# Permuting the contraction order of the expert and router weights, with the normalised rows stored in permuted columns

**Trace summary.** How to read it: one execution, slowest core, us unless ns; L and a number is a source line. 1 busy time by engine, 2 the same in 40 slices (tenths; PEclk the granted TensorE clock), 3 DMA queues, 4 the chain that set the end, 5 groups by cost and what they waited for, 6 DMA issues and landing times. The chain is left out here.

```text
span 1996.9 us, 26921 instructions
## 1 busy us (share of the span) xinstructions
PE 1804.3 (90%) x8987; PEld 1482.5 (74%) x8988; DVE 1181.1 (59%) x2015; ACT 854.9 (43%) x1520; POOL 855.0 (43%) x887
## 2 busy tenths in 40 slices
PE   2999999997999999999995999965999999999970
PEld 2777878764777777777784788854999988888960
DVE  4687889956766766666645555553444444444434
ACT  3535454326777677667684132311222222222214
POOL 0132314103888888888892111122243434434330
PEclk9999999996999999999996999977999999999995
DMA  7656555530000000000006344415899998999948
GB/s 282 197 164 185 172 163 165 147 95 0 6 9 6 9 9 6 11 7 6 11 11 218 105 157 141 143 43 189 278 268 276 279 276 270 278 276 274 272 91 336
DMA packets 216176, 291.05 MB, mean 146 GB/s; under 512 B 24373, under 2 KB 172048, under 8 KB 215834
## 3 DMA queue, kind: packets, MB, share of 16 engines
q1 hardware_dynamic: 193498, 220.60, 33.3%
q0 software_dynamic: 20224, 69.22, 13.9%
q10 hardware_dynamic: 2368, 0.17, 0.1%
HBM read 229.13 MB, written 60.82 MB: 145 GB/s over the span
## 5 line engine op out<-in xcount | busy, mean ns | idle before, releaser
L1212 POOL TENSOR_TENSOR plo<-KR,phi 128x512 fp32r<-128x512 f32 (+1 forms) x320 | 352.3, 1118 | 44.8 <-ACT KR L1171 44.6
L1020 DVE TENSOR_REDUCE cmax<-tbank 128x1 f32<-128x512 f32 (+2 forms) x320 | 193.4, 605 | 106.4 <-PE tbank L835 101.2
L1170 ACT ACTIVATE phi<-tbank 128x512 fp32r<-128x512 f32 (+1 forms) x320 | 170.7, 533 | 141.6 <-PE tbank L884 137.1
L387 PE MATMUL pbank<-hhi,wslhi 128*128 128x512 f32 x512 | 207.9, 406 | 6.7 <-DVE wsllo L440 6.7
L1946 DVE TENSOR_SCALAR xTe<-ebank,modcol 128x256 f32<-128x256 f32 (+1 forms) x128 | 53.7, 472 | 258.9 <-PE ebank L1864 137.6
L387 PE MATMUL pbank<-hhi,wsllo 128*128 128x512 f32 x512 | 201.9, 394 | 0.0
L387 PE MATMUL pbank<-hlo,wslhi 128*128 128x512 f32 x512 | 201.9, 394 | 0.0
L331 POOL DMA_DIRECT2D wmod<-in_w_ada x64 | 48.4, 757 | 305.2 <-DVE macc L519 295.2
L1886 PE MATMUL ebank<-xTe,wg 128*128 128x192 f32 x1024 | 171.8, 326 | 3.1 <-DVE ahi L1974 1.8
L1886 PEld LDWEIGHTS ebank<-xTe,wg 128*128 128x128 f32 x1024 | 167.9, 190 | 7.9 <-DVE ahi L1974 2.1
L1886 PE MATMUL ebank<-xTe,wu 128*128 128x192 f32 x1024 | 171.6, 326 | 0.0
(11 more groups left out here) (283 smaller groups left out, 3976.8 us busy)
## 6 DMA issues: line engine op xcount, KB each, us to landing
wg<-in_w_exp_gate SPq DMA_DIRECT2D x32, 1024.0 KB, 5.9
wu<-in_w_exp_up SPq DMA_DIRECT2D x32, 1024.0 KB, 9.0
wd<-in_w_exp_down SPq DMA_DIRECT2D x32, 1024.0 KB, 7.6
wraw<-in_w_in SPq DMA_DIRECT2D x60, 512.0 KB, 4.2
wmod<-in_w_ada POOLq DMA_DIRECT2D x64, 256.0 KB, 3.4
xt<-in_x SPq DMA_DIRECT2D x4, 2048.0 KB, 12.7
wada<-in_w_ada SPq DMA_DIRECT2D x4, 2048.0 KB, 18.7
mixed<-mix_dram SPq DMA_DIRECT2D x16, 512.0 KB, 4.3
```

The source lines that it names most:

```text
L387: ins = pe.matmul(out, w[:, S % 3, k], h[:, n % 2, k], start=k == 0 and j == 0, stop=k == KD - 1 and j == 2)
L1020: W(ve.tensor_reduce(cmax[:, i % 2, n:n + 1], plain[:, chunk % 2, 0:w], AX.X, ALU.max), plain_read)
L1170: A(act.activation(step_of(phi, m), scores[:, m % 2, j * P:512], ACT.Exp), phi_done)
L1212: po.tensor_tensor(step_of(plo, m), step_of(probs, m), step_of(phi, m).bitcast(F32), ALU.subtract).then_inc(plo_done, 1)
```

**Starting point.**

- median time of 3 runs: 2000.89 us (1994.81 to 2002.94)
- span of the profiled execution: 1996.9 us
- TensorE busy: 1804.3 us, 90%
- VectorE busy: 1181.1 us, 59%
- ScalarE busy: 854.9 us, 43%
- queue of the loads from SyncE: 193498 packets, 220.60 MB

**Task.**

```python
h2 = rms_norm(x, norm2_g) * (1.0 + sc2) + sh2          # (2048, 1024), modulated
g_logits = hf @ w_rg + b_rg                            # 4 groups
e_logits = hf @ w_re + b_re                            # 32 experts, top 2 inside the best group
# for each expert e and the tokens sent to it (xb: rows of h2, 1024 wide)
a = silu(xb @ w_gate[e]) * (xb @ w_up[e])              # w_gate, w_up: (32, 1024, 256)
y = a @ w_down[e]                                      # w_down: (32, 256, 1024)
# y times the token's gate is added to x, then a final rms_norm
```

**Change tried.** The gate, up and router weights are read so that partition `p` holds the rows `8p` to `8p+7`; for gate and up that is one run of 8 KB to a partition, where it was eight runs of 1 KB. To match, VectorE writes `xs` with permuted columns: it reads `x2` at every eighth element (a step of 32 bytes) and writes contiguously. The modulation's columns are summed in the same order, from weights of TensorE that are read at every eighth element, and three small loads bring the bias and the norm's gain in that order. The down weights, the number of operations and the bytes of the weights stay.

```diff
--- before.py
+++ after.py
@@ -1249,7 +1249,7 @@
         mhi, mlo = sb("mhi", [P, 2, 2 * NCH, P], F32R), sb("mlo", [P, 2, 2 * NCH, P], F32R)
         wr, wrs = sb("wr", [P, KD, NR]), sb("wrs", [P, KD, NR])
         shift = sb("shift", [P, KD, P])
-        rbias = sb("rbias", [P, NR])
+        rbias, own = sb("rbias", [P, NR]), sb("own", [P, 3, KD])
         xin, mixed = sb("xin", [P, 2, D]), sb("mixed", [P, 2, 2 * NCH, P])
         sq, sqs = sb("sq", [P, 2 * NCH, P]), sb("sqs", [P, 2, P])
         junk, term = sb("junk", [P, D]), sb("term", [P, D])
@@ -1408,7 +1408,8 @@
             def modulation_columns():
                 pe.wait_ge(ld_macc[1], 16)
                 for k in range(2 * KD):
-                    ins = pe.matmul(turn[:, 0, k:k + 1], macc[:, 2 + k // 4, k % 4 * P:(k % 4 + 1) * P],
+                    half = macc[:, 2 + k // KD * 2:4 + k // KD * 2].rearrange("p a n -> p (a n)")
+                    ins = pe.matmul(turn[:, 0, k:k + 1], half[:, k % KD::KD],
                                     cst[:, C_ONE:C_ONE + 1], start=True, stop=True)
                 ins.then_inc(mod_summed, 1)
 
@@ -1462,7 +1463,8 @@
                 ve.reciprocal(xstat[:, b, 1:2], xstat[:, b, 1:2]).then_inc(x2_step, 1)
                 ve.wait_ge(x2_scale, t + 1)
                 ve.wait_ge(st_xs[b], uses(t, b))
-                ve.tensor_scalar(xs[:, b], x2[:, b], xstat[:, b, 2:3], None, ALU.mult).then_inc(xs_ready, 1)
+                ve.tensor_scalar(xs[:, b].rearrange("t (k p) -> t k p", k=KD), x2[:, b].rearrange("t (p k) -> t k p", k=KD),
+                                 xstat[:, b, 2:3], None, ALU.mult).then_inc(xs_ready, 1)
 
             def logit(t, b):
                 ve.wait_ge(routed, t + 1)
@@ -1492,12 +1494,13 @@
 
             def router_scale():
                 ve.wait_ge(mod_summed, 2)
-                ve.tensor_tensor(modc[:, 16:32], turn[:, 0, 0:16], cols[:, 24:40], ALU.add).then_inc(mod_read, 1)
+                ve.wait_ge(ld_r, 16 * 7)
+                ve.tensor_tensor(modc[:, 16:32], turn[:, 0, 0:16], own[:, 0:2].rearrange("p a k -> p (a k)"), ALU.add
+                                 ).then_inc(mod_read, 1)
                 ve.wait_ge(mod_read, 2)
-                ve.scalar_tensor_tensor(modc[:, 24:32], modc[:, 24:32], 1.0, cols[:, R_N2:R_N2 + 8], ALU.add, ALU.mult
+                ve.scalar_tensor_tensor(modc[:, 24:32], modc[:, 24:32], 1.0, own[:, 2], ALU.add, ALU.mult
                                         ).then_inc(mod_read, 1)
                 ve.wait_ge(mod_read, 3)
-                ve.wait_ge(ld_r, 16 * 4)
                 for k in range(KD):
                     ve.tensor_scalar(wrs[:, k], wr[:, k], modc[:, 24 + k:25 + k], None, ALU.mult)
                     ins = ve.tensor_scalar(shift[:, k], cst[:, C_ONE:C_ONE + P], modc[:, 16 + k:17 + k], None, ALU.mult)
@@ -1519,12 +1522,16 @@
 
         @block.scalar
         def _(act):
-            act.dma_start(wr[:, :, 0:NGRP], T["w_router_group"].rearrange("l (k p) n -> p (l k) n", p=P)
+            act.dma_start(wr[:, :, 0:NGRP], T["w_router_group"].rearrange("l (p k) n -> p (l k) n", k=KD)
                           ).then_inc(ld_r, 16)
-            act.dma_start(wr[:, :, NGRP:], T["w_router_expert"].rearrange("l (k p) n -> p (l k) n", p=P)
+            act.dma_start(wr[:, :, NGRP:], T["w_router_expert"].rearrange("l (p k) n -> p (l k) n", k=KD)
                           ).then_inc(ld_r, 16)
             act.dma_start(rbias[:, 0:NGRP], T["b_router_group"][0, :].partition_broadcast(P)).then_inc(ld_r, 16)
             act.dma_start(rbias[:, NGRP:], T["b_router_expert"][0, :].partition_broadcast(P)).then_inc(ld_r, 16)
+            for j in range(2):
+                act.dma_start(own[:, j], T["b_ada"][0, (3 + j) * D:(4 + j) * D].rearrange("(p k) -> p k", k=KD)
+                              ).then_inc(ld_r, 16)
+            act.dma_start(own[:, 2], T["norm2_g"][0].rearrange("(p k) -> p k", k=KD)).then_inc(ld_r, 16)
 
             def mixers_in(t, b):
                 hold(act, ld_mixed[b], uses(t, b) + 16, passed)
@@ -1771,16 +1778,16 @@
         @block.sync
         def _(sp):
             n_rounds = load_rounds(sp)
-            wgd = T["w_exp_gate"].rearrange("l e (k p) n -> p (l e k) n", p=P)
-            wud = T["w_exp_up"].rearrange("l e (k p) n -> p (l e k) n", p=P)
+            wgd = T["w_exp_gate"].rearrange("l e (p k) n -> p (l e) (k n)", k=KD)
+            wud = T["w_exp_up"].rearrange("l e (p k) n -> p (l e) (k n)", k=KD)
             wdd = T["w_exp_down"].rearrange("l e (k p) n -> p (l e k) n", p=P)
             with sp.Fori(0, n_rounds) as r:
                 with sp.Fori(0, PAIRS) as ep:
                     for b in range(2):
 
                         sp.wait_ge(up_done, r * NEXP + ep * 2 + (b + 1))
-                        sp.dma_start(wg[:, b], wgd[:, bass.ds(ep * 2 * KD + b * KD, KD), :]).then_inc(ld_gu[b], 16)
-                        sp.dma_start(wu[:, b], wud[:, bass.ds(ep * 2 * KD + b * KD, KD), :]).then_inc(ld_gu[b], 16)
+                        sp.dma_start(wg[:, b:b + 1].rearrange("p b k n -> p b (k n)"), wgd[:, bass.ds(ep * 2 + b, 1), :]).then_inc(ld_gu[b], 16)
+                        sp.dma_start(wu[:, b:b + 1].rearrange("p b k n -> p b (k n)"), wud[:, bass.ds(ep * 2 + b, 1), :]).then_inc(ld_gu[b], 16)
                         sp.wait_ge(dlo_ready, r * NEXP + ep * 2 + (b + 1))
                         sp.dma_start(wd[:, b], wdd[:, bass.ds(ep * 2 * KF + b * KF, KF), :]).then_inc(ld_wd[b], 16)
```

**Forecast.** The prediction took TensorE to bound both the expert stage and `mix`. It added 9 us for the `xs` write and 1 us for the modulation columns to 2001 us, giving 2011 us, range 2001 to 2025.

**Effect.** New time over old: 1.0054, so slower.

| | before | after |
|---|---|---|
| median of 6 runs | 2001.85 us (1993.72 to 2003.5) | 2009.29 us (2006.73 to 2013.18) |
| span of the profiled execution | 1996.9 us | 2006.9 us |
| TensorE busy | 1804.3 us | 1808.1 us |
| VectorE busy | 1181.1 us | 1186.4 us |
| queue of the loads from SyncE | 193498 packets | 136154 packets |

The ratio of the two is 1.0054, with a 95% interval of 1.0034 to 1.0073: the change costs about half a per cent.

The account below looks back on a forecast made before the run.

Parts of the forecast that it names:

- nearly even chances of slower and the same: Whole kernel: chance of slower 0.50, of the same 0.44, of faster 0.06.
- The mechanism of the wait: In `mix`: slower `xs` write delays VectorE's scale, ScalarE's root and `xT` copy, then the router's weight loads, 0.35 us a tile.
- One premise: In `mix`: TensorE already waits at the router in each tile, so the delay of the `xs` write passes on in full.
- Its size: In `mix`: the strided `xs` write takes 0.47 to 1.26 us more a tile; 0.6 was taken.
- the lower bound: For the `xs` write in `mix`: 0.47 us more a tile, from a contiguous operation of 1226 ns against 754.
- The term: In `mix`: 15 tiles times 0.6 us for the slower `xs` write, 9 us.
- The columns of the modulation: At the modulation's column sum: 32 weight loads, 6.60 us before, may take a little more when strided, 1 us.
- The longer runs of the gate and up weights: In the expert stage: longer runs can lower the DMA share of 0.94 but take 0 us off TensorE's path.

**Why the prediction was right in time and direction, and where it was off.**

The forecast was 2011 us with a range of 2001 to 2025 and a small loss, at nearly even chances of slower and the same; the kernel takes 2009.29 us, 1.0054 of the kernel before. **The main cause is the write of the normalised rows with a strided read.** VectorE reads every eighth float, and the operation takes 1203 ns (median) instead of 754, in each of 16 tiles. That edit alone, with all loads as before, gives 2008.65 us against 2000.99 us, ratio 1.0041 (1.0026 to 1.0056). It is the largest single part and not the whole: everything but that edit gives 2006.21 us, ratio 1.0025 (1.0016 to 1.0035), and the two losses, 7.7 and 5.2 us, are together more than the 7.4 us of the whole change, all by medians.

- *The mechanism of the wait: right.* The forecast said that the delay goes over the next tile's scale on VectorE, its root on ScalarE and the copy to `xT` behind it, to the router's matmuls on TensorE, which already waited there. The two profiles show each link, and from the first to the last tile TensorE came 6.8 us later, 15 times 0.45 us. One premise was read too broadly: before the change only the weight loads waited (4.1 us in twelve tiles), the matmuls behind them not at all (0.0 us idle, and 3.9 us after). That the delay passes on in full is shown by the tiles' spacing, 14.19 us before and 14.63 us after.
- *Its size: somewhat too high.* The forecast took 0.6 us a tile and held 0.47 us, from a contiguous operation with two inputs (1226 ns), for the lower bound. It was 0.45 us. The bound was no bound: a contiguous operation of another form says little about a strided one with one input. The term was 9 us; between the two profiles the tiles take 6.8 us more, in the profile of the edit alone 8.5 us more, and by the medians the edit alone costs 7.7 us (its interval reaches from 5 to 11 us, so the time alone does not exclude 9).
- *The columns of the modulation: mis-sized, too low.* The forecast put 1 us on 32 strided weight loads of TensorE. Each takes 335 ns instead of 192, and all of them 7.68 us instead of 3.65. Alone they gave ratio 1.0012 (1.0 to 1.0023), 2.7 us by the medians. The forecast was misled by a row that it rested on: 6.60 us for this step in the kernel before, but at a granted clock of 0.50. At the full clock the same contiguous loads take 3.65 us, so the row hid most of what a stride costs: from 6.60 to 7.68 us it is the 1 us of the forecast, from 3.65 us it is four.
- *The longer runs of the gate and up weights: right that they bring next to nothing.* In the stage that loads them TensorE is busy for 100 of 100 us at the full clock, before and after; the DMA share falls from 0.94 to 0.90, and nothing waits for it. Alone they gave 0.9991 (0.9981 to 1.0002). The forecast said 0 us and missed one place: the first gathered rows are fetched while the first experts' weights load, and TensorE waited 7.2 us for them instead of 9.3.
- *A step left out: ScalarE's queue at the start of the stage.* The router loads in their new order hold ScalarE's queue of issues, and three more loads stand behind them, so its first conversion comes at 9.5 us after the first load instead of 5.9, and TensorE starts 3.5 us later. With `xs` written in plain order the rest of the change still cost a ratio of 1.0025 (1.0016 to 1.0035), more than the strided columns' 1.0012 (1.0 to 1.0023), though the two intervals touch; neither the three small loads (0.9996) nor the permuted router loads (0.9997) cost time alone. That they do so together is the likely reading of the traces, not shown by a run of its own; it stays open how much.

That the forecast's time came out so near is in part luck, as the terms that were too high and too low nearly cancel: 9 + 1 us were forecast; measured alone, 7.7 us for the write, 2.7 us for the columns and -1.1 us for the runs give 9.3 us, beside 7.4 us between the medians of the two kernels. Neither sum has a term for the delayed start.

The Trainium skill, "SBUF — State Buffer", section "Door 1: The DMA port swizzle", says that SBUF is read in lines of 16 bytes and that each access which moves to a new line pays, so that four floats is as far as one may step for free. With a step of 32 bytes both readers here agree in kind: VectorE's operation goes from 754 to 1203 ns, TensorE's weight load from 192 to 335 ns at the full clock.

**What to carry to other kernels.**

Before making a load's runs longer, look at whether anything waits for that load: here the DMA engines were at 0.94 and TensorE still had no gap. A permutation that makes DMA's side contiguous moves the stride to an engine; price it where it lands by measuring that very form of instruction, and follow what stands behind it in program order, as an operation of 0.75 us that TensorE does not itself wait for can still be in each tile's cycle. When a row gives the price of a TensorE step, read the granted clock of that stretch beside it.

**What the runs showed of the hardware that was not expected.**

- TensorE's strided weight loads (128x128, float32, a step of 32 bytes) take 335 ns at either clock: at a granted clock of 1.00 in the kernel after (until 1095 us) and at 0.50 in most of the same step of the kernel with only the columns changed. Contiguous ones take 192 ns at 1.00 and 333 ns at 0.50. At the lower clock the stride is nearly hidden: all 32 loads take 7.68 us strided and 6.60 us contiguously, where at the full clock it is 7.68 and 3.65 us.
- With the strided product made twice in each tile the kernel took 2050.63 us, 42 us more than with the strided write alone, where the added waits explain about 19 us. A gap of 1.58 us in TensorE's work was followed there by some 6 us at a granted clock of 0.50 (3 to 7 us in the other tiles, all with gaps of about 1.6 us), while gaps of 0.32 to 0.34 us, in the tiles of the kernel after, left the clock at 1.00. The Trainium skill, "TensorE: Matmul & The Clock Gate", Part 1, calls the throttled clock the default that activity releases, and this trace agrees: 0.50 after the gap, back at full after steady work.
- The router's weights (128 KB) landed 16.9 us after their issue when each partition takes eight consecutive rows, and 8.5 us with rows 128 apart, at the same number of packets by the queue's total (2368 before and with only these loads changed; 2800 after, with three more loads). The next issue in ScalarE's queue took 3.88 us instead of 0.60 with only these loads changed, and 2.36 us in the kernel after. No run told why.
